# Moving the norm products of the mixer output from GpSimd to VectorE

## What was changed

The two products of each block's output norm (gain, then inverse root) are issued by VectorE at the same step, on whole [128 x 8 x 128] operands as before. The semaphores `g_yg` and `g_ap` become `d_gy` and `d_ap`; a block's products count as one row of `d_ap`. The wait for the constant vector falls away from GpSimd, as VectorE has waited for it at its start.

```diff
-    AP_DONE, rows_d, rows_g = {}, 0, 0
+    AP_DONE, rows_d = {}, 0
...
             if step[1][0] == "y":
-                rows_g += 1
-                AP_DONE[step[1]] = 8 * [(g_ap, rows_g)]
+                rows_d += 1
+                AP_DONE[step[1]] = 8 * [(d_ap, rows_d)]
...
-        do = {"N": divided, "ap": ap}        # GpSimd; its own ap(step) is removed with it
+        do = {"N": divided}
...
         def ap(step):                        # VectorE
             key = step[1]
-            if key[0] == "y":
-                return
             i = RS_NO[key]
             dve.wait_ge(a_rs, i + 1)
+            if key[0] == "y":
+                n = key[1]
+                y = yr_sb[:, n % 2, :, :]
+                dve.h.tensor_tensor(y, y, cvec_sb[:, GA:GA + 8].unsqueeze(2).to_broadcast([128, 8, 128]),
+                                    ALU.mult).then_inc(d_gy, 1)
+                dve.wait_ge(d_gy, n + 1)
+                c0 = (n % 4) * 128
+                dve.h.tensor_tensor(hm_sb[:, :, c0:c0 + 128].rearrange("p (a c) t -> p a c t", a=2),
+                                    y.rearrange("p (a c) t -> p a c t", a=2),
+                                    rs_sb[:, i % 2, 0:256].rearrange("p (a t) -> p a t", a=2).unsqueeze(2)
+                                    .to_broadcast([128, 2, 4, 128]), ALU.mult).then_inc(d_ap, 1)
+                return
```

More of the change, by code:

```diff
@@ L271, in build_program @@
     d_den, d_rd, d_mk, d_g1 = [semaphore(n) for n in ("d_den", "d_rd", "d_mk", "d_g1")]
-    d_yg, d_wo, d_far = [semaphore(n) for n in ("d_yg", "d_wo", "d_far")]
-    g_pn, g_yg, g_ap = [semaphore(n) for n in ("g_pn", "g_yg", "g_ap")]
+    d_yg, d_wo, d_far, d_gy = [semaphore(n) for n in ("d_yg", "d_wo", "d_far", "d_gy")]
+    g_pn = semaphore("g_pn")
     wf_in = [semaphore(f"wf_in{i}") for i in range(NWF)]
@@ L471, in divided @@
                                  rd_sb[:, :].unsqueeze(2).to_broadcast([128, 8, 128]), ALU.mult).then_inc(g_pn, 1)
-        def ap(step):
-            key = step[1]
-            if key[0] != "y":
-                return
[L477 to L489, removed]
-        do = {"N": divided, "ap": ap}
+        do = {"N": divided}
         firsts = [l for l in LOADS if l[0] < 0 and l[2][0] == "wu"]
```

## The computation

```python
x = x + 0.5 * swiglu(rmsnorm(x, ffn1_norm_g), ffn1_w_gate, ffn1_w_up, ffn1_w_down)
q, k, v, zg = split(rmsnorm(x, mix_norm_g) @ w_in + b_in)
y_attn = sliding_window_sink_attention(q, k, v, attn_sinks)     # blocks of 128 tokens, 512 wide
y_gmlp = chunked_spatial_gating(gelu(zg), ...)                  # chunks of 128 tokens, 512 wide
y = concatenate([rmsnorm(y_attn, attn_out_norm_g), rmsnorm(y_gmlp, gmlp_out_norm_g)])
x = x + (y @ w_out + b_out)
x = x + 0.5 * swiglu(rmsnorm(x, ffn2_norm_g), ffn2_w_gate, ffn2_w_up, ffn2_w_down)
return rmsnorm(x, final_norm_g)
```

## The kernel as it stood

| what | value |
|---|---|
| median of 3 runs | 1315.78 us (1310.24 to 1316.28) |
| profiled execution, its own time | 1317.16 us |
| its span, slowest core (core 0) | 1315.5 us |
| spans of the 8 cores | 1300.0 to 1315.5 us |
| mean granted TensorE clock, cores | 0.975 to 0.981 |
| TensorE matmul busy | 1200.6 us (91%) |
| VectorE busy | 523.8 us (40%) |
| ScalarE busy | 415.9 us (32%) |
| GpSimd busy | 191.8 us (15%) |
| chain that ended last | PE 72%, DVE 7%, ACT 6%, issue 6%, DMA 5%, POOL 3% |

### Profiler output for the unedited kernel

The page is one execution under the profiler, slowest core; times in us unless marked ns, Lnnn a source line. Parts: engine busy times, 40 slices in busy tenths (PEclk is TensorE's granted clock), DMA queues, the critical chain, the costliest instruction groups (busy, mean ns, idle before and its releaser), DMA issues.

```text
span 1315.5 us, 17629 instructions; the slowest of 8 cores (1300.0 to 1315.5 us)
## 1 busy us (share of the span) xinstructions
PE 1200.6 (91%) x6316; PEld 589.3 (45%) x6408; DVE 523.8 (40%) x931; ACT 415.9 (32%) x568; POOL 191.8 (15%) x220
## 2 busy tenths in 40 slices
PE   5769999999899899998999997999998999989985
PEld 1336656655444344444444443444443444434444
DVE  2312232235335633366543367334655411321235
ACT  3411001122345421555223653225562122112213
POOL 0000100000011430114300115201241000000000
PEclk9879999999999999999999999999998999989988
DMA  7156934433366335744254743547342444644533
GB/s 161 43 91 136 180 55 75 71 67 54 63 94 101 67 54 91 115 79 78 50 90 67 124 74 67 82 78 114 65 83 38 71 74 77 108 86 70 102 72 129
DMA packets 37123, 111.54 MB, mean 85 GB/s; under 512 B 4016, under 2 KB 10672, under 8 KB 37040
## 3 DMA queue, kind: packets, MB, share of 16 engines
q0 software_dynamic: 24080, 92.65, 42.7%
q1 hardware_dynamic: 11728, 17.21, 4.2%
q10 hardware_dynamic: 1232, 0.56, 0.2%
HBM read 194.65 MB, written 8.39 MB: 154 GB/s over the span
## 4 chain that ended last, share of the span: by engine, by line
PE 72%; DVE 7%; ACT 6%; issue 6%; DMA 5%; POOL 3%; DVEq 0%; ACTq 0%; SPq 0%; POOLq 0%
PE psf L578 20%; PE psf L554 19%; PE psf L558 17%; PE psm L750 4%; PE psm L604 2%; PE psm L661 2%; PE psm L684 2%; DMA outT<-yr_sb 2%; DMA wm_sb<-win 2%; POOL pn_sb L470 1%; DVE hm_sb L919 1%; ACT L817 1%; PE psm L673 1%; DVE yr_sb L919 1%; DVE den_sb L1007 1%
## 5 line engine op out<-in xcount | busy, mean ns | idle before, releaser
L554 PE MATMUL psf<-h_sb,wf_sb 128*128 128x512 bf16 (+1 forms) x1546 | 349.7, 365 | 23.3 <-DMA wf_sb<-wup 13.2
L558 PE MATMUL psf<-h_sb,wf_sb 128*128 128x512 bf16 (+1 forms) x1571 | 347.6, 364 | 0.8
L578 PE MATMUL psf<-a_sb,wf_sb 128*128 128x512 bf16 (+2 forms) x1582 | 320.6, 360 | 14.2 <-DVE x_sb L939 6.9
L930 DVE TENSOR_TENSOR a_sb<-silu_sb,psf 128x512 bf16<-128x512 bf16 (+1 forms) x198 | 127.1, 642 | 467.0 <-PE psf L558 356.4
L554 PEld LDWEIGHTS psf<-h_sb,wf_sb 128*128 128x128 bf16 x1584 | 153.2, 98 | 184.5 <-issue 38.4
L578 PEld LDWEIGHTS psf<-a_sb,wf_sb 128*128 128x128 bf16 x1606 | 158.4, 99 | 167.9 <-issue 29.5
L817 ACT ACTIVATE silu_sb<-psf 128x512 bf16<-128x512 f32 (+1 forms) x198 | 111.0, 561 | 372.9 <-PE psf L554 372.4
L558 PEld LDWEIGHTS psf<-h_sb,wf_sb 128*128 128x128 bf16 x1584 | 156.0, 99 | 161.3 <-issue 4.2
L939 DVE SCALAR_TENSOR_TENSOR x_sb<-psf,x_sb 128x512 f32<-128x512 f32 (+1 forms) x152 | 90.6, 603 | 168.6 <-PE psf L578 164.7
L461 POOL DMA_DIRECT2D wf_sb<-wup x88 | 47.4, 540 | 550.7 <-PE psf L558 367.5
L817 ACT ACT_TABLE_LOAD x39 | 50.0, 1283 | 130.0 <-PE psf L554 129.6
(11 more groups left out here) (83 smaller groups left out, 748.3 us busy)
## 6 DMA issues: line engine op xcount, KB each, us to landing
wf_sb<-wup POOLq DMA_DIRECT2D x88, 512.0 KB, 5.7
wf_sb<-wdn POOLq DMA_DIRECT2D x31, 704.0 KB, 7.1
wm_sb<-win POOLq DMA_DIRECT2D x28, 512.0 KB, 6.6
wm_sb<-wout POOLq DMA_DIRECT2D x16, 512.0 KB, 6.0
outT<-yr_sb SPq DMA_DIRECT2D x24, 256.0 KB, 3.3
x_sb<-xT SPq DMA_DIRECT2D x2, 2048.0 KB, 20.6
x_sb<-xT SPq DMA_DIRECT2D x2, 1536.0 KB, 8.3
outT<-yr_sb SPq DMA_DIRECT2D x16, 128.0 KB, 2.0
```

The costliest lines, as they stand in the source:

```text
L554: m = pe.h.matmul(pg[:, 0:n], w[:, 0, d, :], h_sb[:, d, c0:c0 + n], start=d == 0, stop=d == 7)
L558: m = pe.h.matmul(pu[:, 0:n], w[:, 1, d, :], h_sb[:, d, c0:c0 + n], start=d == 0, stop=d == 7)
L578: m = pe.h.matmul(po[:, 0:n], w[:, l, k * 128:(k + 1) * 128], a_sb[:, l, c0:c0 + n], start=l == 0, stop=l == 10)
L930: dve.h.tensor_tensor(a_sb[:, lf % 11, c0:c0 + n], silu_sb[:, g % 2, 0:n], BANK["up", g][:, 0:n], ALU.mult).then_inc(d_a, 1)
```

## A guess before measuring

TensorE was taken to bound the stage, with some 26 us of short waits open to the change. Gains of 5 and 3 us, nothing net at the division and 2 us charged gave -6: 1309 us predicted, between 1298 and 1320.

## Measured

New time over old: 1.0096, so slower.

The changed kernel took 1326.58 us (median of 4 runs, 1325.42 to 1329.65) beside 1316.03 us for the kernel before: a ratio of 1.0096, 95% interval 1.0065 to 1.0127 (the quotient of the two medians, 1.0080, lies within it). The profiled execution took 1325.42 us; the spans of its cores ran from 1313.2 to 1323.9 us, core 6 the slowest. TensorE was busy 1209.2 us (1200.6 before), VectorE 538.7 (523.8), GpSimd 119.8 (191.8). The mean granted TensorE clock of the eight cores fell from 0.978 to 0.973. In the sessions of the experiments the kernel before took 1315.33 us (the first three experiments) and 1315.03 us (the last two).

A forecast was written before the change was run, and what follows sets the result against it.

The forecast's parts named there:

- The division, priced "nothing net": Division on GpSimd: starts earlier there, but VectorE has 2.45 us of products ahead of its sums; nothing net.
- VectorE's growth, charged 2 us: VectorE's fullest blocks, busy 11.0 of 13 us, get late evictions and late scores; 2 us lost.
- The holds of VectorE by GpSimd: GpSimd's products slow VectorE operations (0.167 us up to 2.10), feeding the scores' 12.3 us wait; 3 us back.
- The output projection: TensorE's 6.1 us wait there for the last block's products shrinks, the pair being 2 us shorter; about 5 us back.
- The price of the two products on VectorE: Both products on VectorE, estimated at 2.45 us a block, 39 us in all.
- The way to the other side: Products ahead of VectorE's gating and sums: half of 16 blocks pay 2.45 us, +20 against -6, 1330 us; slower: 0.16.

The follow-up runs named there:

- the first three experiments: Changed kernel with products behind gating and sums, 1301.62 us; with products cut to one token, 1297.12 us; kernel before with two idle VectorE reductions added, 1351.16 us.
- the last two: Changed kernel with VectorE's order sums, products, gating: 1329.60 us; changed kernel with the order gating, products, sums: 1321.21 us.

## Review

### Why the prediction was wrong

The main cause of the measured outcome: the two products, 2.44 us a block, stand in VectorE's queue ahead of two short steps of later blocks, the gating and the sums whose reciprocals the division on GpSimd needs. TensorE needs both results two matmul groups later, while it needs the products only at the output projection, behind the tile's last block. On GpSimd the products had run beside gating and sums. TensorE's wait for the divided scores, ahead of their transposes, rose from 7.3 to 18.8 us, and its waits behind the gating from 1.7 to 9.4 us. With the same products on VectorE put behind gating and sums, the kernel took 1301.62 us, 0.9907 of the kernel before, instead of 1326.58 us, 1.0096 of it. Putting only the gating first gave 1321.21 us, putting only the sums first 1329.60 us.

- **The division, priced "nothing net": this step failed.** The prediction set GpSimd's earlier start of the division against VectorE's 2.45 us ahead of the sums, and let them cancel. The division begins when the later of the two engines is ready, and that was VectorE already: in the kernel before GpSimd stood idle for VectorE's reciprocals ahead of 13 of the 16 divisions, and GpSimd itself was the later in only three, by some 0.7 us each. Taking 4.45 us a block off GpSimd could start the divisions earlier by only about 2 us in all, while 2.44 us on VectorE went into the chain to the transposes wherever products stand ahead of sums, in 8 of the 16 blocks: in one late slot the division began 6.11 us after VectorE came free for it, and 4.24 before. On one core the transposes of these 8 blocks waited 17.6 us instead of 5.95. A time added on one engine and a time taken off another cancel only where both lie on the same chain.
- **The gating was not in the sum.** It stands behind the products as well, and TensorE's waits behind it are the 9.4 us above. It freed PV's PSUM bank late (4.2 us of waiting for 1.7), and the squares of the gated y came late to their sums (2.8 us, none before).
- **VectorE's growth, charged 2 us, argued from its busy share.** The fullest blocks were to pay, by late evictions and scores. Neither was seen: the scores waited 5.2 us after, less than before. A slot in which VectorE had stood idle for 2.35 us just before the products paid too, with a wait of 1.41 us where there had been none: the order in its queue counted, not its share.
- **The clock was not in the sum.** On one core the mixer's stage grew by 13.6 us, of which 6.6 us were waits and 6.6 us the same matmuls taking longer; the eight cores' mean granted clock went from 0.978 to 0.973. Around five of the six waits of 2.4 to 2.5 us at the transposes the granted clock was 0.79 over 8 us, and 1.00 around the sixth.
- **The holds of VectorE by GpSimd: right, and too small.** While GpSimd multiplied, operations of VectorE took longer, and the end of that was put at 3 us; the scores' wait for VectorE fell from 12.3 to 5.2 us. With the products cut to one token on VectorE the kernel took 1297.12 and 1300.38 us, 0.9885 of the kernel before, so taking them off GpSimd is worth about 15 us, with all that hangs on it: the holds, the output projection and the clock.
- **The output projection: right, and too large.** Its wait for the last block's products was to win 5 us; it went from 6.1 to 3.3 us.
- **The price of the two products on VectorE,** 2.45 us a block, measured 2.44.
- **The way to the other side named the mechanism.** The prediction also priced the case that the products, ahead of gating and sums, make half of the 16 blocks pay their whole 2.45 us, with 1330 us; 1326.58 us came out. That the numbers are so near is partly luck. Eight blocks paid at the division indeed, but for their place in the order and not for a full VectorE, and with some 11.7 us on one core (17.6 less 5.95) and not 20; the late gating and the lower clock made up the rest. Tied to VectorE being full, the case got too small a chance (0.16 for anything slower by over 0.5%); the kernel's order of steps, which shows what stands behind the products, would have given it the main place.

What stays open: adding 2.4 us a block to VectorE in the kernel before, with GpSimd's products kept, cost 33 to 36 us, more than the 28 us that lie between the changed kernel and the one with its products cut to one token (1.0096 and 0.9885 of 1316 us). The holds and the lower clock (0.965 to 0.971 by core) fit it, but their shares were not separated.

### What to carry to other kernels

When work moves to an engine with an in-order queue, look at what stands right behind it there and how soon its reader needs that, before looking at the engine's busy share: here the same products on VectorE made the kernel 1.0% slower in one place and 0.9% faster a few instructions later. Work whose result is needed late goes behind work whose result is needed soon. The GPSIMD Engine Reference of the Trainium skill ("Engine selection") prefers VectorE for elementwise operations and calls GpSimd about 2x slower for those with two inputs. These runs agree on the price of one instruction (1.22 us against 1.94 and 2.51). They also show that the kernel's time can still go the other way.

### What the runs showed of the hardware

A product on GpSimd and an operation with two SBUF inputs on VectorE hold each other, and the held one can lose nearly a whole instruction of the other: VectorE's, with only four elements a partition, took 167 ns alone and 2098 ns at most beside GpSimd's products. VectorE's second product took up to 2732 ns beside GpSimd's division, 1224 alone, and the division up to 2667 ns, 1890 alone. A reduction of 1024 elements with one SBUF input took 1201 to 1221 ns in all 32 places, with GpSimd's products kept in the kernel. Of six waits of TensorE of 2.4 to 2.5 us on one core, five had part of the 8 us around them at the 1.2 GHz level (granted clock 0.79) and one had not, and half of the time lost in the stage on that core was not waiting.
